# Order of weight splitting and bank evacuation in a two-layer hybrid decoder trunk

**Profile.** How to read it: one execution, slowest core, us unless ns; L and a number is a source line. 1 busy time by engine, 2 the same in 40 slices (tenths; PEclk the granted TensorE clock), 3 DMA queues, 4 the chain that set the end, 5 groups by cost and what they waited for, 6 DMA issues and landing times.

```text
span 1494.8 us, 21863 instructions
## 1 busy us (share of the span) xinstructions
PE 1469.7 (98%) x7765; PEld 1227.9 (82%) x7765; DVE 946.6 (63%) x2197; ACT 628.0 (42%) x1499; POOL 74.7 (5%) x79
## 2 busy tenths in 40 slices
PE   8999999999999999999999999999999999999997
PEld 6788888888888888888877887888888888878885
DVE  6866766655556676465677667656555667754544
ACT  6543434434344444243444334344344444434333
POOL 1000000000001000000100000000000000000011
PEclk9999999999999999999999999999999999999998
DMA  6334453234235543432342345422343355433322
GB/s 166 94 86 120 106 121 79 64 84 101 77 77 135 140 114 92 115 104 71 99 111 72 105 113 132 102 64 71 87 97 78 102 128 133 118 106 92 103 75 92
DMA packets 259264, 150.51 MB, mean 101 GB/s; under 512 B 47482, under 2 KB 247764, under 8 KB 259156
## 3 DMA queue, kind: packets, MB, share of 16 engines
q1 hardware_dynamic: 259156, 149.11, 38.4%
HBM read 118.67 MB, written 2.10 MB: 81 GB/s over the span
## 4 chain that ended last, share of the span: by engine, by line
PE 89%; DVE 4%; ACT 2%; issue 2%; DMA 1%; SPq 1%; POOL 0%; ACTq 0%; POOLq 0%; DVEq 0%
PE D L764 23%; PE D L766 22%; PE D L765 22%; PE Ob L955 7%; PE T L933 4%; PE S L921 2%; PE S L920 2%; PE S L910 1%; DVE w_lo L1310 1%; PE Mb L971 1%; PE Mb L845 1%; PE Ob L959 1%; DMA arena<-rcs 1%; ACT w_hi L1081 1%; PE D L777 1%
## 5 line engine op out<-in xcount | busy, mean ns | idle before, releaser
L764 PE MATMUL D<-h_hi,w_hi 128*128 128x512 f32 x1264 | 537.5, 425 | 2.7 <-DVE zs L1459 2.7
L766 PE MATMUL D<-h_lo,w_hi 128*128 128x512 f32 x1264 | 496.0, 392 | 0.0
L765 PE MATMUL D<-h_hi,w_lo 128*128 128x512 f32 x1264 | 494.3, 391 | 0.0
L1310 DVE TENSOR_TENSOR w_lo<-raw,w_hi 128x512 fp32r<-128x512 f32 (+2 forms) x504 | 292.4, 622 | 162.5 <-ACT w_hi L1081 162.2
L1189 ACT ACTIVATE probs<-probs,nmax 128x128 f32<-128x128 f32 (+3 forms) x256 | 142.0, 556 | 399.1 <-DVE nmax L1559 399.1
L1081 ACT ACTIVATE w_hi<-raw 128x512 fp32r<-128x512 f32 (+2 forms) x504 | 256.7, 558 | 60.7 <-DMA raw<-in_w_in_dram 44.9
L766 PEld LDWEIGHTS D<-h_lo,w_hi 128*128 128x128 f32 x1264 | 237.2, 188 | 53.1
L764 PEld LDWEIGHTS D<-h_hi,w_hi 128*128 128x128 f32 x1264 | 238.8, 189 | 43.7 <-issue 4.6
L765 PEld LDWEIGHTS D<-h_hi,w_lo 128*128 128x128 f32 x1264 | 239.4, 189 | 30.4 <-issue 0.5
L1559 DVE CUSTOM_DVE_ANT_0 probs<-S,maskb 128x128 f32<-128x128 f32 (+3 forms) x256 | 115.2, 487 | 40.9 <-PE S L921 25.0
L546 DVE COPY pT<-T 128x128 f32<-128x128 f32 (+3 forms) x160 | 77.7, 488 | 80.4 <-PE T L933 80.0
(11 more groups left out here) (249 smaller groups left out, 1607.0 us busy)
## 6 DMA issues: line engine op xcount, KB each, us to landing
raw<-in_w_in_dram SPq DMA_DIRECT2D x124, 512.0 KB, 4.0
arena<-rcs SPq DMA_DIRECT2D x48, 256.0 KB, 4.4
raw<-in_w_in_dram SPq DMA_DIRECT2D x32, 256.0 KB, 4.0
arena<-rcs SPq DMA_DIRECT2D x64, 128.0 KB, 2.3
raw<-in_w_out_dram SPq DMA_DIRECT2D x16, 512.0 KB, 3.6
raw<-in_w_ple_gate_dram SPq DMA_DIRECT2D x16, 512.0 KB, 3.6
rcs<-rx SPq DMA_DIRECT2D x80, 64.0 KB, 2.0
raw<-in_cmp_w_k_dram SPq DMA_DIRECT2D x8, 512.0 KB, 3.8
```

Of the source, the lines that this page charges most:

```text
L764: pe.matmul(o, w_hi[:, sl, cs], hi[:, k, :], start=(k == 0), stop=False)
L765: pe.matmul(o, w_lo[:, sl, cs], hi[:, k, :], start=False, stop=False)
L766: ins = pe.matmul(o, w_hi[:, sl, cs], lo[:, k, :], start=False, stop=last)
L1310: TT(w_lo[:, sl, half], raw[:, ring(L, t, RAW), half], f(w_hi[:, sl, half]), ALU.subtract).then_inc(M["dve_lo"], 1)
```

**Timings so far.**

| | before |
|---|---|
| time, median of 3 runs | 1498.74 us (1497.97 to 1499.55) |
| profiled execution: its own time / its span | 1496.63 us / 1494.8 us |
| TensorE matmul (PE) busy | 1469.7 us, 98% of the span |
| TensorE weight load (PEld) busy | 1227.9 us, 82% |
| VectorE (DVE) busy | 946.6 us, 63% |
| ScalarE (ACT) busy | 628.0 us, 42% |
| GpSimd (POOL) busy | 74.7 us, 5% |
| mean granted TensorE clock | 0.997 of full speed |
| chain that ended last, by engine | PE 89%, DVE 4%, ACT 2%, issue 2%, DMA 1%, SPq 1% |
| HBM read over the span | 118.67 MB, 81 GB/s |

**Reference program.**

```python
for i in range(DEPTH):
    h = rmsnorm(x, norm_g[i])
    proj = h @ w_in[i]                 # qa ka va fa za | qb kcb vcb ksb vsb kwb vwb gb zb | qc kc vc zc | mg
    ya = forgetting_attention(qa, ka, va, logf) * silu(za)
    k_cmp = compress_blocks(kcb, ...)  # hid = silu(flat @ w1 + b1); hid @ w2, flat of 2048 columns
    v_cmp = compress_blocks(vcb, ...)
    yb = nsa_attention(qb, rope(qb), k_cmp, v_cmp, k_sel, vsb, k_win, vwb, gates) * silu(zb)
    yc = differential_attention(rope(qc), rope(kc), vc, lam, ...) * silu(zc)
    g = sigmoid(mg)                    # three gates of 1024 channels
    merged = g[0] * (ya @ w_br_a[i]) + g[1] * (yb @ w_br_b[i]) + g[2] * (yc @ w_br_c[i])
    x = x + merged @ w_out[i]
    x = x + sigmoid(x @ w_ple_gate[i]) * (p[i] @ w_ple[i])
return rmsnorm(x, final_g)
```

**Patch.** A new function names the tiles that evacuate first: all but kcb, vcb, w1k and w1v. For these the call that splits the weights of tile t+2 is moved, on ScalarE (hi) and on VectorE (lo), from before the evacuation of tile t to behind it. The order at the ends of the four excluded kinds is as before, and so is the code behind the list of items (the last branch tiles, the output projection, the last gates). The number of slots is 3 before and after.

```diff
+def evacuates_first(tiles, t):
+
+    return tiles[t][0] not in ("kcb", "vcb", "w1k", "w1v")
...
                             D = Dn[ring(L, t, 2)]
-                            hi(t + 2)
+                            if not evacuates_first(tiles, t):
+                                hi(t + 2)
                             if kind in ACT_EVAC:
                                 act.wait_ge(M["pe_dense"], t + 1)
...
                                 A(hth, hacc, ACT.Tanh, scale=0.5).then_inc(M["act_hid"], 1)
+                            if evacuates_first(tiles, t):
+                                hi(t + 2)
...
                             Db = Dn[ring(L, t, 2)]
-                            lo(t + 2)
+                            if not evacuates_first(tiles, t):
+                                lo(t + 2)
                             if kind in DVE_EVAC:
                                 dve.wait_ge(M["pe_dense"], t + 1)
...
                                     TT(acc[:, n, :], acc[:, n, :], rt[:], ALU.add).then_inc(M["dve_acc"], 1)
+                            if evacuates_first(tiles, t):
+                                lo(t + 2)
```

**Outcome.** Change in run time: +0.61%.

The changed kernel takes 1507.12 us (median of 4 runs, 1506.9 to 1507.37) beside 1498.36 us before (median of 4 runs too): a ratio of 1.0061, 95% interval 1.0049 to 1.0072. It is slower by about 9 us.

A forecast was written before the change was run, and what follows sets the result against it. TensorE, busy 98% of the span, was taken as the bound, so only late tile starts count. Terms +7, +2, -1.4 and -1 us, with some stalls absorbed, gave about +5 us: 1504 us, range 1494 to 1514.

The forecast's parts named there:

- busy shares would not count, only late tiles: TensorE is 98% busy, so time moves only where a tile starts late for split weights or its accumulation bank.
- Short windows at the compression tiles: At ends like kwb's, a 1.5 us window must hold some 2.0 us; seven places in each layer, about 7 us lost.
- Gate and branch pairs: Stages 4 to 10: longer windows, a few tenths lost where ScalarE comes late from two exponentials, together 1 to 3 us.
- What it gives back at za3: Where ScalarE is already late, evacuating first gives back about 0.7 us in each layer, 1.4 us in all.
- Small gains elsewhere: At other places, small gains of the same kind from evacuating first, 1 us together.
- The strongest way to the other side: Attention work hides stalls at short tiles, late evacuations dominate: 1494 us; chance of faster 0.24.

**Why the prediction was right in direction and range, and too small.**

The prediction was slower, 1504 us within 1494 to 1514; measured were 1507.12 us. It forecast +5 us and the change cost 9. That the sum came as near as it did owes something to luck: its largest term was too large and its second far too small, and the two errors partly cancel.

**The main cause of the outcome.** The change turns hidden work into exposed work. With three slots the split of the weights of tile t+2 (w_hi on ScalarE, then w_lo on VectorE) needs nothing of tile t, so both engines mostly did it while they would have waited for tile t's last matmul. Evacuating tile t's bank first puts 1.14 us of w_hi and 1.29 us of w_lo behind that matmul. That costs time only where something TensorE needs soon stands close behind the tile's end, and those places are few: with the new order at only the 8 tile ends a layer ahead of a compression tile the kernel took 3.4 us more, at only the 16 ahead of a branch tile 6.1 us more. On balance these 24 of the 79 changed ends of a layer account for the whole slowdown (0.23% and 0.44%, beside 0.61%); at the other 55, losses of about 3 us and gains of nearly as much cancel.

**That busy shares would not count, only late tiles: half right.** TensorE was 98% busy before and is after, and time did come from waits. But the prediction looked only at two deadlines, bank and split weights at the start of tile t+2. With the matmul starts of both traces lined up one by one, late tile starts are 3.0 us behind compression tiles and 1.2 us at zc3, a gate tile behind the last branch tile (all sums over both layers). Attention work held up is larger: 3.3 us at transposes that waited for exponentials and 3.6 us, some of it DMA timing, at the scores of the last mixer (units 9 to 11), which waited for rotated keys. This is the step that failed. Both engines run their lists in order, so whatever is moved behind a tile's last matmul also moves all that follows it in the list. With the new order at three gate tiles a layer alone (zc0 to zc2), whose ends stand right in front of the rotation of the keys, the kernel took 3.2 us more; the scores of units 10 and 11 came late, those of unit 9 did not. Unit 9 came late in the full change only, where the rotated queries ahead of its keys were placed 1.2 us later too.

**Short windows at the compression tiles, 7 us by forecast: right mechanism, wrong size.** The forecast took seven places a layer at 0.5 us. Three tiles started late (vsb0 0.25, kwb0 0.8, za3 0.45 us in each layer), the others did not. A transpose that waits for its exponential, which was not foreseen, lost 0.8 us more in each layer. These places lost 4.6 us in all, and the kernel with the new order there alone was 3.4 us slower where the forecast's terms, 7 lost and 1.4 given back, gave 5.6. At kwb0's end the distance from its last matmul to the next large tile was foreseen to grow by 0.5 us and grew by 0.45.

**Gate and branch pairs, 1 to 3 us by forecast: mis-sized.** The new order there alone cost 6.1 us. The window of a branch tile is indeed mostly long enough: one tile start a layer (zc3, 0.6 us each) was late. In that kernel's trace the keys account for 2.7 us and one product of probabilities and values for 0.6 us; the remaining 1.4 of 5.9 us is spread over many places, much of it at the start and the end of the kernel.

**What it gives back at za3, 1.4 us by forecast: right.** There ScalarE comes late from two exponentials, and the wait of TensorE at the start of vwb0, two tiles after za3, fell from 1.35 to 0.69 us; the tile started 0.7 us earlier in each layer.

**Small gains elsewhere, 1 us by forecast: too small.** At va0 the evacuation used to come late for two reasons, and the transposes behind it came 0.9 us forward in one layer and 1.4 in the other. In the first layer ScalarE reaches the tile's end late, from other work, and had the 1.15 us split still ahead of it. In the second it sat idle for 7.71 us in front of the split, whose weights had not landed, and could not evacuate the finished bank behind it in its list. With the new order at va0 and za3 alone the kernel was 2.8 us faster than before (ratio 0.998). That is the rule behind both signs: where the split can be done before the last matmul, splitting first is free; where the engine arrives after it, or the weights do, evacuating first is better.

**The strongest way to the other side** held that stalls at short tiles would be hidden and late evacuations dominate. The gains were there, about 4 us in all; the stalls were not all hidden.

What stays open: one transpose of the last unit before the third mixer (T86), later by 0.7 us over both layers, moved by 0.3 us in kernels that changed nothing near it, and 2.3 us of the traced difference are spread over many places and the start.

**What to carry to other kernels.**

Before moving independent work behind a wait, ask at each place whether the engine reaches that wait early or late, and read it from the idle time in front of the instruction that waits: 1.92 us before the evacuation of the tile qa1 meant that the split ahead of it was free. Read the idle time in front of the independent work as well: 7.71 us in front of a split that waited for its own weights held up an evacuation that was ready. Move it only at such places, as at two tiles of a layer here (-2.8 us), not by kind of tile (+9 us). Two engines in a producer and consumer chain need the same order: changing ScalarE's alone cost 25 us and VectorE's alone 13, both together 9.

Then follow not only the buffers that the moved work fills or frees, but all that stands behind it in the engine's list, and look for the item with the least slack, here the rotation of the keys, whose result reached TensorE through a DMA with 0.3 us or less to spare before units 10 and 11. Unit 9 had 1.3 us and took a delay of 1.0 us without loss.

**What the runs showed of the hardware.**

Where w_lo met GpSimd's product it took much longer. Two w_lo in a row take 1.28 us alone. They took 2.38 us beside GpSimd's product of the rotation in the changed kernel, before unit 10 (VectorE, then GpSimd):

```profile
502.01 2.38 DVE L1318 TENSOR_TENSOR w_lo<-raw,w_hi 128x512 fp32r<-128x512 f32 x2
```

```profile
502.32 1.53 POOL L724 TENSOR_TENSOR rcs<-rcs,sinT 128x512 f32<-128x512 f32 x1 [12.92 <-DMA rcs<-rx]
```

Each row of VectorE holds two instructions. The first began 0.3 us ahead of the product and took its usual 0.68 us, while the product took 1.53 us instead of 1.29; the second began behind the product and took 1.78 us. Of the 504 w_lo of this line, every one of more than 0.9 us (7 before, 12 after) overlaps a GpSimd instruction that began ahead of it. Five of the 12 are new, four of them in front of the rotation of the keys, where the new order puts w_lo beside the product that it used to precede. A w_lo that began 0.5 us behind one of GpSimd's 128x4 instructions kept its 0.69 us.

The Trainium skill, "SBUF — State Buffer", section "Summary: rules for kernel authors", says that when VectorE has two inputs in SBUF while a GpSimd operation reads SBUF, the one that issues second is blocked until the first has finished. The traces agree for GpSimd's 128x512 instructions: w_lo has two such inputs, and the pair took 1.10 us more. They do not show it for the 128x4 ones, where w_lo took no longer.

How much of the slowdown this makes was not isolated by a run. One place gives an estimate: with the new order at zc0 to zc2 alone, a pair of w_lo began at 498.16 us, just behind the product, and took 2.25 us, and the rotation went on at 500.34. Had the pair taken 1.28 us, the rotation could have gone on at about 499.4, 0.1 us behind the product's end at 499.26 instead of 1.1.
